# Block 1 of a two-block model: partial sums of shift and scale stored in another order, and their column products in smaller groups

### Which function is being tuned?

```python
def first_block(x, c, w_ada, b_ada, g_norm1, w_in, ...):
    h = x
    c_act = jax.nn.silu(c)                        # (1, 1024)
    mod = c_act @ w_ada[l] + b_ada[l]             # (1, 6 * 1024)
    sh1, sc1, ga1, sh2, sc2, ga2 = jnp.split(mod, 6, axis=-1)
    u = modulate(rmsnorm(h, g_norm1[l]), sh1, sc1)
    y = hybrid_mixer(u, w_in[l], ...)             # u @ w_in, convolution, linear attention
    h = h + ga1[:, None, :] * y
    u2 = modulate(rmsnorm(h, g_norm2[l]), sh2, sc2)
    y2 = hierarchical_moe(u2, ...)                # 32 experts, two for each token
    h = h + ga2[:, None, :] * y2
    ...                                           # final modulation, then the second model
```

### What does the change do?

For pieces 6 to 9, `acc` holds the sums in another order: entry `8 q + k` of the two pieces together stands at `k * 128 + q` in place of `8 q + k`. VectorE still reads the weights in their order, and writes the partial sum, and reads it back, with a step of 128 elements (512 bytes) from one element to the next. The stationary operand of each column is then 128 neighbours in place of one in eight. The second half of the columns of `sc2` moves from behind the first half to behind half a group of products (group 15).

```diff
@@ ada_columns_of_two
-                strided_acc = flat(acc[:, :, :]).rearrange("p (q k) -> p k q", k=KD)
+                by_k = flat(acc[:, :, :]).rearrange("p (k q) -> p k q", k=KD)
                 for k in range(4 * half, 4 * half + 4):
-                    last = nc.tensor.matmul(bank[5][:, k:k + 1], strided_acc[:, k, :], ones[:, 0:1],
+                    last = nc.tensor.matmul(bank[5][:, k:k + 1], by_k[:, k, :], ones[:, 0:1],
                                             start=True, stop=True)
@@ project
                             if g == COLUMNS_IN:
                                 ada_columns_of_two(6, c)
+                            elif (g, c) == (G_R, 0):
+                                ada_columns_of_two(8, 1)
@@ after the groups
                     if kind == "ada" and n == 9:
                         ada_columns_of_two(8, 0)
-                        ada_columns_of_two(8, 1)
@@ ada_sum
-                st(nc.vector.tensor_scalar(acc[:, i % 2, :], w[:, 0, :], c_act[:, 0:1], None, ALU.mult))
+                part_sum = acc[:, i % 2, :]
+                if 6 <= i < 10:
+                    at = (i % 2) * 64
+                    part_sum = flat(acc[:, :, :]).rearrange("p (k q) -> p q k", k=KD)[:, at:at + 64, :]
+                    w = w.rearrange("p n (q k) -> p n q k", k=KD)
+                st(nc.vector.tensor_scalar(part_sum, w[:, 0], c_act[:, 0:1], None, ALU.mult))
                 for k in range(1, KD):
                     st.sync()
-                    ins = nc.vector.scalar_tensor_tensor(out=acc[:, i % 2, :], in0=w[:, k, :],
-                                                         scalar=c_act[:, k:k + 1], in1=acc[:, i % 2, :],
-                                                         op0=ALU.mult, op1=ALU.add)
+                    ins = nc.vector.scalar_tensor_tensor(out=part_sum, in0=w[:, k], scalar=c_act[:, k:k + 1],
+                                                         in1=part_sum, op0=ALU.mult, op1=ALU.add)
```

### Where does the old version spend its time?

One profiled execution on the slowest core, in us unless ns is written; L12 is line 12 of the kernel. 1 busy time (PEld: TensorE's weight loads), 2 busy tenths in 40 slices (PEclk: granted clock), 3 DMA queues, 4 the chain that ended last, 5 costly groups with the idle time before them and its releaser, 6 DMA issues.

```text
span 2260.7 us, 29889 instructions
## 1 busy us (share of the span) xinstructions
PE 2181.7 (97%) x12532; PEld 1481.2 (66%) x12532; DVE 1239.4 (55%) x2256; ACT 426.7 (19%) x858; POOL 50.3 (2%) x85
## 2 busy tenths in 40 slices
PE   7999999999999979999999999999999998999998
PEld 5778853433333337866968678856884976687873
DVE  2898431110111036676776766677666867667675
ACT  1122322001000012101232321101210132322110
POOL 1000100000000000000000000000000000000000
PEclk9999999999999999999999999999999999999999
DMA  9656578999999994445241435436453423245441
GB/s 405 273 229 264 221 243 352 421 422 421 422 420 422 422 366 146 152 167 180 100 163 45 149 122 182 154 130 222 151 186 130 168 93 115 78 150 183 158 181 42
DMA packets 174382, 500.27 MB, mean 221 GB/s; under 512 B 7128, under 2 KB 99560, under 8 KB 144048
## 3 DMA queue, kind: packets, MB, share of 16 engines
q1 hardware_dynamic: 169664, 481.23, 56.3%
q0 software_dynamic: 4448, 16.73, 2.3%
q10 hardware_dynamic: 144, 0.52, 0.1%
HBM read 491.64 MB, written 6.82 MB: 220 GB/s over the span
## 4 chain that ended last, share of the span: by engine, by line
PE 83%; DMA 9%; DVE 5%; ACT 1%; issue 1%; SPq 0%; POOL 0%; DVEq 0%; POOLq 0%
PE bank L2507 23%; PE bank L2555 11%; DMA ring<-in_w 8%; PE bank L1525 7%; PE bank L950 6%; PE bank L2620 6%; PE bank L1566 3%; PE bank L3050 2%; PE bank L2868 2%; PE bank L3123 2%; PE bank L1616 2%; PE bank L1053 1%; PE bank L1084 1%; PE bank L2599 1%; DMA ring<-in_first_pieces 1%; PE bank L1550 1%
## 5 line engine op out<-in xcount | busy, mean ns | idle before, releaser
L2507 PE MATMUL bank<-Tw,Sx 128*128 128x256 f32 x1032 | 229.9, 379 | 0.0
L2507 PEld LDWEIGHTS bank<-Tw,Sx 128*128 128x128 f32 x1032 | 193.0, 190 | 24.6
L1986 DVE TENSOR_TENSOR sg<-sg,bank 128x512 f32<-128x512 f32 x16 | 11.0, 688 | 282.3 <-PE bank L1525 282.3
L2507 PE MATMUL bank<-ring,xT 128*128 128x256 f32 x688 | 155.5, 379 | 0.0
L950 PE MATMUL bank<-xT,ring 128*128 128x256 f32 x640 | 144.0, 385 | 0.0
L2507 PEld LDWEIGHTS bank<-ring,xT 128*128 128x128 f32 x688 | 130.5, 190 | 18.0 <-issue 0.5
L950 PEld LDWEIGHTS bank<-xT,ring 128*128 128x128 f32 x640 | 122.9, 193 | 19.9 <-issue 2.9
L1525 PE MATMUL bank<-ring,xg 128*64 128x512 f32 x512 | 116.1, 601 | 19.4 <-DMA ring<-in_w 19.4
L1566 PE MATMUL bank<-ring,hTg 128*64 128x512 f32 x512 | 113.4, 595 | 0.0
L3547 DVE TENSOR_TENSOR whole<-bank,part 128x256 f32<-128x256 f32 (+1 forms) x133 | 57.5, 432 | 98.5 <-PE bank L2507 97.4
L2555 PE MATMUL bank<-Tw,Sx 128*128 128x512 f32 x240 | 108.9, 592 | 0.0
(11 more groups left out here) (643 smaller groups left out, 3752.7 us busy)
## 6 DMA issues: line engine op xcount, KB each, us to landing
ring<-in_w SPq DMA_DIRECT2D x128, 1024.0 KB, 23.9
ring<-in_ffn_w_in SPq DMA_DIRECT2D x88, 1024.0 KB, 7.7
ring<-in_first_pieces SPq DMA_DIRECT2D x33, 2048.0 KB, 12.0
more<-in_w SPq DMA_DIRECT2D x48, 1024.0 KB, 23.6
ring<-in_ffn_w_out SPq DMA_DIRECT2D x20, 2048.0 KB, 7.8
ring<-in_w_mix_in SPq DMA_DIRECT2D x12, 2048.0 KB, 8.0
ring<-in_xattn_w_kv SPq DMA_DIRECT2D x5, 2048.0 KB, 8.1
spare<-in_w SPq DMA_DIRECT2D x8, 1024.0 KB, 26.5
```

The lines of the kernel that those rows point to most:

```text
L2507: last = nc.tensor.matmul(bank[BANK_OF[name]][:, 0:SEQ], lhs(k), rhs(k), start=(k == 0), stop=(k == 3))
```

### What were the times without the change?

| | |
|---|---|
| median of the runs (lowest to highest) | 2255.75 us (2255.62 to 2256.31) |
| the profiled execution, its span | 2262.45 us, 2260.7 us |
| TensorE (PE) busy | 2181.7 us, 97% of the span |
| VectorE (DVE) busy | 1239.4 us, 55% of the span |
| 0 to 120 us: PE, DVE busy; DMA share | 120.00, 74.99 us; 0.84 |
| 120 to 240 us: PE, DVE busy; DMA share | 120.00, 104.48 us; 0.58 |
| 240 to 345 us: PE, DVE busy; DMA share | 100.42, 35.42 us; 0.70 |
| 420 to 800 us: PE, DVE busy; DMA share | 351.05, 42.33 us; 1.01 |
| waits of DVE between 66 and 120 us | 1.25, 1.06 and 0.98 us |

### What happened to the run time?

New time over old: 1.0048, so close to no change.

The changed kernel takes 2267.12 us (median; 2264.34 to 2268.41) against 2255.99 us for the kernel before, timed beside it. The ratio is 1.0048, with a 95% interval of 1.0033 to 1.0062: it is slower by 11.1 us.

A forecast was written before the change was run, and what follows sets the result against it. TensorE sets block 1's end with VectorE almost level; three stepped sums add 9.0 us, less 2.3 us of waits gives 6.7, plus about 0.2 from the fourth: 2255.75 + 7, about 2263 us, range 2251.5 to 2273 us.

The forecast's parts named there:

- the direction and the mechanism: Block 1: VectorE, nearly level with TensorE, gets longer and TensorE's gain becomes waiting; slower by over 0.2%, chance 0.57.
- TensorE's saving: Block 1's columns: four groups of four drop from 1.85 to 1.05 us each, 3.2 us saved, 1.6 before the KS wait.
- The sum: Whole kernel: 6.7 us delay at the first KS plus about 0.2 us at the second, about 7 us slower.
- a dearer step: VectorE's stepped sums: at 0.6 us more an operation, the kernel takes about 2269 us.
- the price of the step: VectorE's stepped sums: 0.4 us more an operation, 0.2 us on a sum's first; 9.0 us over three sums.
- the waits that VectorE was to give up: VectorE ahead of the first KS: about 2.3 us of waits, 1.06 for columns, absorb part of the 9.0 us added.
- the slack ahead of the second KS: Second attention level: KS ends at 137.45 us, wanted at 141.87; the later column saving takes 1.6 us of this.
- the fourth sum: VectorE between first and second KS: adds 3.0 us, of which about 0.2 us shows.
- nothing is absorbed later: Expert stage: its loads follow buffers block 1 frees, so the delay of 7 us passes through whole.

### Why was the prediction right, and where its sum fell short?

The main cause of the loss of 11.1 us is that VectorE's scalar_tensor_tensor takes 1.09 to 1.12 us instead of 0.75 us when it writes and reads back its sum with a step of 128 elements, in a stretch where VectorE's path to the attention is level with TensorE's. With the same sums written plainly, from weights already stored in the wanted order, the operation took 0.75 us again and the kernel 2252.01 us, 4.0 us under the time before. With the regrouping alone (only the second half of the `sc2` columns moved) it took 2255.99 us, against 2256.02 before: nothing. KS below is the operand that VectorE prepares for each level of the attention; TensorE cannot start the level without it. The four stepped sums are called 6 to 9, after their pieces of weights.

**Right: the direction and the mechanism.** The prediction said that TensorE's saving would turn into waiting, since VectorE, nearly level with it, gets longer. The saving is there: at the full clock four columns take 0.95 to 1.05 us instead of 1.85. In the changed kernel TensorE waits 3.02 and 2.85 us for the first and second KS, where before it waited 0.33 us for the first. The sum came to 7 us, under two thirds of the loss. The measured time lies inside the stated range, but the upper part of that range stood for a dearer step; the step cost slightly less than assumed, and the rest of the loss came from waits and from a slack that was smaller than read.

**Right in size by luck: the price of the step.** It was put at 0.4 us an operation and 0.2 us on the first of a sum; the trace shows 0.36 (7.99 against 5.48 us for seven) and 0.19. But the sum reached 0.4 by adding two stepped operands at 0.2 each, the price of a tensor_scalar with one. A stepped read of the weights alone, with the sum written and read back in runs of 64 neighbours, already cost 0.39 us (8.20 us for seven). So the stepped write and read-back together cost no more than the other operand alone; which of the two costs is open. The Trainium skill has prices in "Vector Engine (DVE) Microarchitecture Reference", section "5.2 Measured stream behaviour on trn2", for a program with two sources of 32-bit integers and jumps of 4 KB: 1.054 ns per element with all operands contiguous, 1.73 with one source jumping at every element, 1.71 with the output jumping, 1.76 with both sources. By those figures an estimate for 512 elements is 0.34 to 0.36 us more; the steps here are smaller, and the traces come near it, with 0.36 us for write and read-back and 0.39 us for the weights. The same table has 2.50 ns for both sources, or the output alone, at a step of 24 words, by which an estimate would be 0.74 us more; no step measured here cost that much.

**Wrong in size: the waits that VectorE was to give up.** The prediction subtracted 2.3 us of VectorE's waits ahead of the first KS, and came to a delay of 6.7 us. VectorE gave up none of it: it waited 2.74 us there (2.58 + 0.16), against 1.78 us (0.72 + 1.06) in the kernel with the regrouping alone. Those waits are for a group of TensorE's products (group 8) and for the columns behind it, and TensorE itself was late, in two steps that the prediction did not have. It stood still for 4.50 us in the middle of the group for sum 7, which the stepped sums 6 and 7 had delayed; then its granted clock was 0.50, the lower of its two levels, and 16 instructions took 6.36 us instead of 3.70. So the three sums, each timed from its first operation to its last (2.72 + 2.64 + 2.70 = 8.06 us more), came through whole, and 0.96 us of waiting on top: 9.03 us at the first level. This wait is a feedback of the same step and the smaller part of the loss: with sum 7 moved ahead of the convolution's taps it was gone, and the kernel still took 2263.88 us (3.2 us less than the changed kernel, which is not clear of noise), with a wait of 9.04 us for KS in its place. In that order VectorE did give up its waits for TensorE, as the prediction had assumed, and the first level stood 6.9 us behind that of the regrouping alone, both counted from the same product ahead of the stretch (126.44 - 76.42 against 118.87 - 75.76 us). So the term that was mis-sized is this subtraction: in the order of the change the waits grew by 0.96 us, and they went away only where TensorE did not wait for sum 7.

**Wrong in size: the slack ahead of the second KS.** The prediction took it from the trace before, 137.45 against 141.87 us, 4.4 us, and let only 0.2 us of the fourth sum show. In that execution 32 instructions between the first two levels of the attention took 10.01 us, where two times 16 took 3.70 + 3.70 us with the regrouping alone. There KS was ready at 136.67 us (135.97 + 0.70) and wanted at 138.10: the slack is 1.4 us. The timeline and the table by stage of the kernel before show it, with a granted clock of 0.50:

```profile
132.02 10.01 PE L950 MATMUL bank<-xT,ring 128*128 128x256 f32 x32
```

```profile
130.00:132.00 2.00, 2.00 (x10) 2.00 (x10) 2.00 (x5) 0.23 (x1) 0.00 (x0) 0.75 0.67 270
132.00:136.00 4.00, 4.00 (x11) 3.19 (x12) 4.00 (x10) 2.11 (x2) 0.00 (x0) 0.50 1.02 438
```

After the saving of 1.6 us on the columns nothing was left of that slack; the fourth sum added 2.7 us (3.0 foreseen), and TensorE waited 2.85 us. With 9.03 - 1.6 + 2.85 the delay at the second level is 10.3 us (10.38 in the traces), instead of the 7 us foreseen.

**Right: nothing is absorbed later.** The delay is 10.83 us at the convolution's product, 10.85 us at the first product of the experts (346.48 against 335.63 us), 14.1 us near their end (827.38 against 813.30) and 12.0 us at the end of the span, all against the kernel with the regrouping alone and from one execution of each; the medians differ by 11.1 us. The load that stands just ahead of that first product is issued 10.84 us later (344.82 against 333.98 us), so the expert stage moves with block 1, as the prediction had it. The swing to 14.1 us and back was not followed up.

What stays open is the use of the regrouping. Before it, the granted clock was 0.50 from 131 us to about 136 us in the profiled execution; it fell towards the end of sixteen instructions with a single column each. With the columns split in two halves the clock stayed at 1.00. The medians of the two kernels are nevertheless the same, so it is not shown that the fall happens in every execution.

### What carries over to other kernels?

Before a stride is moved from one engine to another, look at which engine's path ends last in that stretch, and count how often each pays: here 32 instructions lost 0.11 us each on TensorE (eight took 1.85 instead of 0.95 us), and the cure cost 28 operations 0.36 us each on an engine with hardly any slack. If the stride can be put into the layout of the weights in memory, neither engine pays. A wait of the second engine is slack only if what it waits for does not itself come later with the change; and a slack read from one execution should be taken where the granted clock was 1.00.

### What did the runs show of the hardware?

- VectorE, scalar_tensor_tensor on 512 float32 elements: 752 ns plain, 1086 to 1124 ns with output and one source stepped by 512 bytes, 1130 to 1159 ns with the other source alone stepped by 32 bytes.
- A tensor_scalar of the same size: 486 ns plain, about 0.67 to 0.69 us in either stepped form.
- A tensor_tensor of the same size with every operand stepped by 8 bytes: 0.69 us, against 0.68 us in runs of 128.
- TensorE, weight load of 128 columns of float32: 192 ns contiguous, 334 ns with a step of 32 bytes.
- TensorE after standing still: after a wait of 4.50 us the granted clock was 0.50 to 0.52 for about 6 us, and 16 instructions of 256 columns took 6.36 us, against 3.70 us at 1.00. After a wait of 9.04 us it was 0.50, and the level's 16 instructions took 3.78 us instead of 2.05. After waits of 3.02 and 2.85 us it was 1.00.
